# Page maxima of the decode softmax half a tile slot later, value products one slot later, in a one-core decoder layer

**Profiler page.** How to read it: one execution, slowest core, us unless ns; L and a number is a source line. 1 busy time by engine, 2 the same in 40 slices (tenths; PEclk the granted TensorE clock), 3 DMA queues, 4 the chain that set the end, 5 groups by cost and what they waited for, 6 DMA issues and landing times. The chain is left out here.

```text
span 3617.1 us, 50173 instructions
## 1 busy us (share of the span) xinstructions
PE 3383.4 (94%) x19459; PEld 2706.6 (75%) x19489; DVE 1476.7 (41%) x2775; ACT 845.9 (23%) x1791; POOL 546.8 (15%) x481
## 2 busy tenths in 40 slices
PE   5879899999999898899999999998799999999999
PEld 3667677777777666677788778887688888888887
DVE  2028677777776767762244641111000005111111
ACT  4011345444441111212111222223100005000000
POOL 0002333332333232331000011101000000000000
PEclk8989999999999999999999999999899999999999
DMA  9875677777777675675310011103010103200102
GB/s 338 251 231 162 205 251 235 250 232 247 232 253 238 215 239 187 214 248 165 112 57 24 24 52 43 47 12 131 33 47 23 46 24 121 64 27 26 52 26 94
DMA packets 342053, 495.47 MB, mean 137 GB/s; under 512 B 59761, under 2 KB 264842, under 8 KB 340674
## 3 DMA queue, kind: packets, MB, share of 16 engines
q1 hardware_dynamic: 338688, 488.22, 41.5%
q0 software_dynamic: 1536, 4.20, 0.4%
q10 hardware_dynamic: 1618, 0.26, 0.0%
HBM read 465.76 MB, written 26.85 MB: 136 GB/s over the span
## 5 line engine op out<-in xcount | busy, mean ns | idle before, releaser
L1144 PE MATMUL Z<-W,hT 128*128 128x256 f32 x4608 | 1072.3, 388 | 1.8 <-PEq L116 1.8
L1144 PEld LDWEIGHTS Z<-W,hT 128*128 128x128 f32 x4608 | 868.3, 192 | 209.8 <-issue 97.5
L1801 PE MATMUL Z<-W,hT 128*128 128x256 f32 x2048 | 469.7, 383 | 7.2 <-PEq L116 5.2
L2202 PE MATMUL Z<-W,hT 128*128 128x256 f32 x2048 | 454.6, 380 | 4.2 <-PE DB L2213 2.4
L2136 PE MATMUL Z<-W,hT 128*128 128x256 f32 x2048 | 445.0, 379 | 1.2 <-ACT small L2264 1.2
L2202 PEld LDWEIGHTS Z<-W,hT 128*128 128x128 f32 x2048 | 389.5, 191 | 60.5 <-issue 7.6
L2136 PEld LDWEIGHTS Z<-W,hT 128*128 128x128 f32 x2048 | 388.1, 190 | 56.6 <-issue 4.4
L1801 PEld LDWEIGHTS Z<-W,hT 128*128 128x128 f32 x2048 | 380.4, 191 | 57.1 <-DMA big<-in_cache_diff_k_dram 5.4
L780 POOL TENSOR_TENSOR big<-big,qib 128x256 f32<-128x256 f32 x256 | 233.9, 931 | 868.4 <-DMA big<-in_cache_idx_k_dram 709.2
L922 DVE TENSOR_REDUCE page_sc<-big 128x16 f32<-128x1024 f32 x256 | 309.7, 1210 | 1.5 <-POOL big L784 0.9
L911 DVE TENSOR_TENSOR big<-big,qb 128x1024 f32<-128x1024 f32 x192 | 256.6, 1337 | 56.7 <-DMA qb<-zs_d 41.9
(11 more groups left out here) (481 smaller groups left out, 3219.8 us busy)
## 6 DMA issues: line engine op xcount, KB each, us to landing
big<-in_cache_diff_k_dram SPq DMA_DIRECT2D x256, 512.0 KB, 4.4
big<-in_cache_diff_v_dram SPq DMA_DIRECT2D x256, 512.0 KB, 5.0
W<-in_w_in_dram SPq DMA_DIRECT2D x27, 2048.0 KB
W<-in_w_in_dram SPq DMA_DIRECT2D x74, 512.0 KB, 7.1
W<-in_w_out_dram SPq DMA_DIRECT2D x8, 2048.0 KB
W<-in_w_ple_gate_dram SPq DMA_DIRECT2D x8, 2048.0 KB, 8.3
W<-in_w_in_dram SPq DMA_DIRECT2D x15, 1024.0 KB
big<-in_cache_idx_k_dram SPq DMA_DIRECT2D x256, 32.0 KB
```

The source lines that it names most:

```text
L1144: mm = pe.matmul(Z[b][:, 0:CW], hT[:, 8 * f + k, n * P:(n + 1) * P], Wr[:, q % 3, k, :], start=(f == 0 and k == 0), stop=(f == 1 and k == 7))
L1801: mm = pe.matmul(Z[b][:, 0:CW], hT[:, 8 * f + k, n * P:(n + 1) * P], Wr[:, q % 3, k, :], start=(f == 0 and k == 0), stop=(f == 1 and k == 7))
L2202: pe.matmul(Z[b][:, 0:CW], hT[:, k, t * P:(t + 1) * P], W[:, 1 - s, k, :], start=(k == 0), stop=(k == KT - 1))
```

**Starting point.**

| what | value |
|---|---|
| median of 3 runs | 3617.54 us |
| profiled execution: time, span | 3618.84 us, 3617.1 us |
| TensorE matmul busy (PE) | 3383.4 us, 94% of the span |
| VectorE, ScalarE, GpSimd busy | 41%, 23%, 15% of the span |
| projections of group A (L1144) | 4608 matmul instructions, 1072.3 us busy, 1.8 us idle before them |
| value products of group A (L1166) | 2112 matmul instructions, 164.0 us busy, 8.2 us idle before them |
| granted TensorE clock, mean | 0.972 of full speed |

**Computes.**

```python
h = _rmsnorm(x, pre_w)
z = h @ w_in                                  # 2048 x 6980
# group A, 8 heads, two softmaxes per head; s runs over the past pages and the new token
s1 = jnp.einsum('bqhd,bshd->bhqs', q1, k1) * scale
s2 = jnp.einsum('bqhd,bshd->bhqs', q2, k2) * scale
pr = jax.nn.softmax(s1, axis=-1) - lam * jax.nn.softmax(s2, axis=-1)
oa = jnp.einsum('bhqs,bshd->bqhd', pr, v)
oa = _rmsnorm(oa, sub_w) * (1.0 - lam_init)
oa = oa.reshape(b, t, D_A) * jax.nn.silu(ga)
# group B: an indexer takes the top 256 keys of each query, then attention over them
o = jnp.concatenate([oa, ob], axis=-1) @ w_out
```

**Patch.** On TensorE, `page_turn` moves from behind the scores of slot 0 to behind its first half projection, and `page_broadcast` from the second place to the third. On VectorE, `page_scale` moves behind the first key product (`keys`, page 0), `page_shift` behind the second group of key work, and `page_total` behind the third. The value products start with 2 pages in slot 0 instead of 3, slot 3 does 5 instead of 4, and the value pages of the first half are loaded one page step later.

```diff
-        VALUES = (3, 5, 5, 4, 4, 4, 4, 4)
+        VALUES = (2, 5, 5, 5, 4, 4, 4, 4)
         VFIRST = [sum(VALUES[0:t]) for t in range(NT)]
-        VPLACES = {3: (2, 3, 4), 4: (0, 2, 3, 4), 5: (0, 1, 2, 3, 4)}
-        VLOAD = {0: (0,), 1: (1,), 2: (2,), 3: (), 4: (3,), 5: (4,), 6: (5,), 7: (6, 7), 8: (8,), 9: (9,), 10: (10,), 11: (11, 12),
-                 **{p: (p + 1,) for p in range(12, NPG)}}
+        VPLACES = {2: (3, 4), 3: (2, 3, 4), 4: (0, 2, 3, 4), 5: (0, 1, 2, 3, 4)}
+        VLOAD = {0: (0,), 1: (1,), 2: (2,), 3: (), 4: (), 5: (3,), 6: (4,), 7: (5, 6), 8: (7,), 9: (8,), 10: (9,), 11: (10, 11),
+                 12: (12,), 13: (13,), 14: (14,), 15: (15, 16), **{p: (p + 1,) for p in range(16, NPG)}}
...
                             maxima(a, t)
-                            if t == 0:
-                                page_scale(it)
                         elif 1 <= t <= NSEL:
                             index_tile(t, 0)
                         keys(it, 4 * t)
                         if it >= 1:
+                            if t == 0:
+                                page_scale(it)
                             combine(a, t)
-                            if t == 0:
-                                page_shift(it)
                         keys(it, 4 * t + 1)
+                        if it >= 1 and t == 0:
+                            page_shift(it)
                         if it == 0 and 1 <= t <= NSEL:
                             index_tile(t, 1)
-                        if it >= 1 and t == 0:
-                            page_total(it)
                         if it >= 1 and t == 1:
                             coefficients(it)
...
                         keys(it, 4 * t + 2)
+                        if it >= 1 and t == 0:
+                            page_total(it)
                         keys(it, 4 * t + 3)
...
                             scores(a, t)
-                            if t == 0:
-                                page_turn(it)
                             if t == 1:
                                 page_sums(it)
...
                         project(it, t, 0, 0)
                         place(it, t, 1)
                         if it >= 1 and t == 0:
-                            page_broadcast(it)
+                            page_turn(it)
                         project(it, t, 1, 0)
...
                         place(it, t, 2)
+                        if it >= 1 and t == 0:
+                            page_broadcast(it)
                         project(it, t, 0, 1)
```

**Effect.** Change in run time: +0.51%.

The changed kernel takes 3639.58 us (median of 6 runs, 3635.78 to 3642.5) and the kernel before, run beside it, 3621.44 us (6 runs, 3614.71 to 3625.27). The ratio is 1.0051, 95% interval 1.0038 to 1.0064: slower by half a per cent, outside the forecast range and on the other side.

A forecast was written before the change was run, and what follows sets the result against it. The prediction took TensorE to bound the stage; 11 us kept in iterations 5 to 8 less about 6 us lost in iterations 1 to 4 gave about 5 us gained, so 3612 us, range 3599 to 3624.

The forecast's parts named there:

- the waits for VectorE's copy of the sample products and for the last tile: TensorE at an iteration's start: seven waits, 12.8 us, and two, 11.8 us; a 3.7 us half projection goes in front.
- about 20 us at most: Ceiling on TensorE's gain at iteration starts: 12.8 us of sample-product waits plus 8 us of the two long tile waits.
- 11 us in iterations 5 to 8: Gain kept in the iterations without counts, summed as 1.2 + 4 + 4 + 1.8 us.
- 4 us each were hoped: TensorE's two long waits for the previous head's last tile: about 4 us of each covered by the half projection.
- 0.6 us of each 1.8: VectorE, iteration start: page_scale, about 1 us, leaves the query-row wait, so an ordinary iteration keeps about 1.2 of 1.8 us.
- the later counts: ScalarE, iterations 1 to 4: counts about 4 us later make page_sums 1 to 2 us later net, about 6 us lost.
- The way to a slower end: Counts' 4 us show at page_sums in four iterations, start gains lost at transposes: 12 us more, about 3629; slower 0.12.

**Why the prediction was wrong.**

The main cause of the 18 us: at the start of every iteration but the last, TensorE is held by a chain on VectorE that starts only when the decode query row lands (7.9 us into slot 0 of iteration 3) and runs through the first key product, the combine (VectorE's last step on the probabilities, which TensorE's transposes need), the key work and the natural tile (VectorE's copy of a finished attention tile) to page_sums (TensorE's sums over the page exponentials, in slot 1). The change takes waits and one value product out of TensorE's list ahead of that chain's end, so that TensorE only comes sooner to its next wait, and puts page_scale (VectorE's maxima over the pages) into the chain: TensorE's waits in slot 0 rose from 33.0 to 41.7 us. With the row's DMA issued earlier the changed kernel took 3612.8 us instead of 3639.6, while the kernel before gained only 11 us by the same move (3606.8); the change's cost fell from 18 us to about 3, and by the two intervals (an estimate) it then lies between 2 gained and 9 lost.

How the late row costs is seen directly only in part. In the traces slots 0 to 3 are 7.3 us longer with the change, and slots 4 and 5 13.1 us, where TensorE waits longer for the combine (21.0 instead of 13.7 us) and for value pages (4.7 instead of 0.8). With the row early in both kernels slots 4 and 5 are still 6.0 us longer with the change. What lengthens them stays open.

- **That the waits for VectorE's copy of the sample products and for the last tile would shrink behind a half projection: right.** They fell from 24.6 us (12.8 and 11.8) to 8.0.
- **That what they lose is gained, about 20 us at most and 11 us in iterations 5 to 8: wrong, and this is the step that failed.** It took TensorE's longest waits for the bound, and the sum put new waiting at the transposes for the combine at only 0.6 us an iteration. In slot 0 the transposes of iterations 2 to 8 waited for nothing in the kernel before, but the margin was small: in iteration 2 the combine ended at 590.13 us and the matmul of the transposes began at 590.91. With less ahead of them TensorE came to the transposes 4.1 us sooner in iteration 3, and they waited 33.3 us in all instead of 2.0. page_sums' short waits, 0.35 to 1.7 us in each of six iterations, were read as a small item. They were a sign that TensorE met VectorE's chain there already: with the value part of the change alone, one product fewer in slot 0, they grew from 6.6 to 15.0 us. Only iteration 8, without key work, kept the gain: its slot 0 got 4.0 us shorter. Iterations 6 and 7, of which 4 us each were hoped, got 2.0 and 2.4 us longer.
- **That page_scale behind the first key product costs 0.6 us of each 1.8: too small.** In iteration 3 the combine ended 1.67 us later in the slot, page_scale's own instructions and a combine that slowed beside GpSimd. Putting page_scale alone back ahead of the key product took 8 to 9 us off the change (3630.2 us).
- **That the later counts (ScalarE's steps of the indexer's threshold search) cost about 6 us at page_sums: not borne out as the cost.** page_sums waited 5.6 us after the change and 6.6 before. Putting page_shift and page_total (VectorE's steps before and after the page exponential) back early made the changed kernel about 10 us slower (3649.2 us), with page_sums at 5.4. VectorE then waited 7.7 us for TensorE's late broadcast, but TensorE's own waits hardly grew; 7.8 us of it is busy time of TensorE in slot 0, on the same instructions.
- **The value part (one value product moved from slot 0 to slot 3, later loads of value pages) was given no price.** Alone in the kernel before it cost about 15 us (3633.6 us): page_sums waited 15.0 instead of 6.6 us, the fifth product of slot 3 cost 0.74 us where nothing waited, and the projections were busy 10.3 us longer, with ten matmuls taking 4.54 us behind a wait of 2.98.
- **The lowered clock was left out.** In iteration 3 the granted clock was 1.00 while TensorE was busy and 0.50 in the 5 us behind a 2.97 us wait; sixteen projection matmuls took 6.08 instead of 3.72 us. So a moved wait can cost more than its length, and a wait that goes can give back more: in iteration 8 the sixteen behind the wait of 1.84 us took 5.39 us at a granted clock of 0.68, and 3.70 at 1.00 without it. The length of the wait alone does not decide, since behind the 3.32 us of iteration 3 they took 3.72. The Trainium skill, "TensorE: Matmul & The Clock Gate", part 1, says that "the default state is throttled, and activity releases the throttle". The two stretches of iteration 3 agree.
- **The way to a slower end was named**, that the gains would be lost again at the transposes, but taken to be unlikely (0.12 for slower by over 0.3%) and put at 3629 us.

The costs of the parts do not add up. The value part alone cost 15 us and all of the change but the late page_scale about 10. That fits parts that move the same wait, but no run shows it. Nor is it shown why the changed numbers of value products with the old order of loads cost 29 us (3650.7 us): the DMA queue then waited 203 us for value buffers instead of 140, and slot 3 got 22.4 us longer.

**What to carry to other kernels.**

Before taking a wait off the busiest engine, follow the next wait behind it on the same engine: where several short waits for one other engine follow, that engine's chain may set the time, and work between them may cost nothing, as the value product of slot 0 did here. Look for what starts that chain, here the load of one row to all 128 partitions, which stood behind a value page and two weight loads in its queue. The trace counts it as 512 KB, as much as each of those, and 6.3 to 9.2 us from issue to landing; issuing it earlier gave more than any reordering here. Work that fits into a wait should stay in it.

**What the runs showed of the hardware that was not expected.**

Some small VectorE instructions become slow beside a GpSimd elementwise instruction. In the timeline of the kernel with the value part alone, where L743 is a GpSimd product of 1024 columns:

```profile
773.11 2.33 POOL L743 TENSOR_TENSOR W<-W,kiT 128x1024 f32<-128x1024 f32 x1
773.20 2.27 DVE L1047 TENSOR_SCALAR small<-small 128x6 int32<-128x6 f32 x1
```

The six-column instruction took 2.27 us and ended with GpSimd's; in the same slot with the change whole, where the two did not overlap, it took 0.17. Over the nine traces, in iterations 1 to 8 of this stage, it took 0.17 us in all 84 cases with no GpSimd instruction beside it and 0.59 to 2.29 in all 195 with one. VectorE's reductions of 1024 columns took 1.20 to 1.22 us either way, so not every instruction slows. In the same way the combine's two instructions, 0.41 and 0.78 us in iteration 3 of the changed kernel, overlapped a GpSimd product, and took 0.22 and 0.35 us in the kernel before, where it began later. The later page_scale moved the combine beside that product in each of iterations 1 to 7: its last step took 0.70 to 0.82 us there, and 0.35 in the kernel before. The Trainium skill, "GPSIMD Engine Reference", section 1, lists GpSimd's interfaces to the on-chip memory as shared with VectorE, with contention for instructions of two memory inputs or in a two-port mode; the trace agrees for the combine's last step, which reads two tensors, and which mode the six-column one ran in is not shown by any run.
